# Five rotary-angle steps of VectorE at another place in its fixed order, in a hybrid attention block on eight cores

## The diff under test

In VectorE's first list the five steps `ang:0` to `ang:4` are taken from the places among blocks 0 to 2 and put behind the steps `s:12`, `s:13`, `s:14`, `s:15` and `s:16`. The step `s:0`, the low part of block 0, is put ahead of `wq:0,0`, which squares a part of chunk 0. No operation is added, removed or altered; the lists of the other engines are the same (that of SYNC only stands at another place in the text). In the diff, lines that differ only because the text flows anew are kept, as the list is one string.

```diff
--- before.py
+++ after.py
@@ -163,13 +163,13 @@
         s:29 r1:30 wh:6,0 x:31 kev:24 wh:6,1 zx:23 c:22 ue:5,1 wh:6,2 c:23 s:30 wh:6,3 r1:31 kev:25 zx:24 s:31 kev:26
         ue:5,3 c:24 zx:25 zx:26 kev:27 c:25 c:26 zx:27 c:27""",
     "VECTOR": """
-        r0:0 r2:0 wq:0,0 s:0 wq:0,1 ang:0 te:0 ws:0 r0:1 wh:0,0 wh:0,1 wh:0,2 wh:0,3 r2:1 ang:1 s:1 r0:2 ang:2 r2:2 te:1
-        ang:3 s:2 ang:4 ue:0,1 r0:3 te:2 r0:4 r2:3 r2:4 r0:5 s:3 r2:5 te:3 s:4 s:5 up:0 ue:0,3 te:4 ws:1 wh:1,0 wh:1,1
-        wh:1,2 wh:1,3 r0:6 ar:0 r0:7 r2:6 s:6 a:0 r0:8 ar:1 r2:7 r0:9 z:0 l:0 s:7 a:1 r2:8 z:1 l:1 ue:1,1 ar:2 s:8 a:2
-        r2:9 ws:2 ar:3 s:9 z:2 wh:2,0 r0:10 r0:11 wh:2,1 wh:2,2 a:3 l:2 r2:10 wh:2,3 z:3 ar:4 ue:1,3 r0:12 s:10 r2:11
-        a:4 l:3 r2:12 z:4 s:11 r0:13 r0:14 ar:5 a:5 ue:2,0 l:4 r0:15 z:5 ar:6 s:12 l:5 a:6 ws:3 z:6 ar:7 wh:3,0 r2:13
-        ue:2,2 r0:16 l:6 s:13 wh:3,1 wh:3,2 a:7 wh:3,3 z:7 l:7 ar:8 ue:3,0 r2:14 a:8 s:14 ar:9 z:8 r2:15 r2:16 r0:17
-        r0:18 l:8 a:9 s:15 ue:3,2 r2:17 z:9 l:9 ws:4 r0:19 s:16 wh:4,0 wh:4,1 ar:10 r0:20 a:10 wh:4,2 wh:4,3 s:17 ar:11
+        r0:0 r2:0 s:0 wq:0,0 wq:0,1 te:0 ws:0 r0:1 wh:0,0 wh:0,1 wh:0,2 wh:0,3 r2:1 s:1 r0:2 r2:2 te:1 s:2 ue:0,1 r0:3
+        te:2 r0:4 r2:3 r2:4 r0:5 s:3 r2:5 te:3 s:4 s:5 up:0 ue:0,3 te:4 ws:1 wh:1,0 wh:1,1 wh:1,2 wh:1,3 r0:6 ar:0 r0:7
+        r2:6 s:6 a:0 r0:8 ar:1 r2:7 r0:9 z:0 l:0 s:7 a:1 r2:8 z:1 l:1 ue:1,1 ar:2 s:8 a:2 r2:9 ws:2 ar:3 s:9 z:2 wh:2,0
+        r0:10 r0:11 wh:2,1 wh:2,2 a:3 l:2 r2:10 wh:2,3 z:3 ar:4 ue:1,3 r0:12 s:10 r2:11 a:4 l:3 r2:12 z:4 s:11 r0:13
+        r0:14 ar:5 a:5 ue:2,0 l:4 r0:15 z:5 ar:6 s:12 ang:0 l:5 a:6 ws:3 z:6 ar:7 wh:3,0 r2:13 ue:2,2 r0:16 l:6 s:13
+        ang:1 wh:3,1 wh:3,2 a:7 wh:3,3 z:7 l:7 ar:8 ue:3,0 r2:14 a:8 s:14 ang:2 ar:9 z:8 r2:15 r2:16 r0:17 r0:18 l:8 a:9
+        s:15 ang:3 ue:3,2 r2:17 z:9 l:9 ws:4 r0:19 s:16 ang:4 wh:4,0 wh:4,1 ar:10 r0:20 a:10 wh:4,2 wh:4,3 s:17 ar:11
         r2:18 r0:21 z:10 ue:4,0 r2:19 l:10 a:11 z:11 ar:12 l:11 s:18 r2:20 a:12 ar:13 ws:5 z:12 s:19 a:13 ar:14 l:12
         r0:22 z:13 wh:5,0 r0:23 l:13 a:14 ue:4,2 s:20 ar:15 z:14 wh:5,1 l:14 r2:21 a:15 z:15 r2:22 r0:24 r0:25 s:21
         ar:16 r2:23 l:15 s:22 a:16 wh:5,2 z:16 s:23 l:16 ar:17 a:17 r2:24 z:17 l:17 ar:18 s:24 r0:26 a:18 r2:25 wh:5,3
@@ -198,6 +198,10 @@
 
 
 ORDER = {
+    "SYNC": """
+        wl:8,0 wl:8,1 wl:8,2 wl:8,3 wl:9,0 wl:9,1 wl:9,2 wl:9,3 wl:10,0 wl:10,1 wl:10,2 wl:10,3 ot:0 ot:1 wl:11,0
+        wl:11,1 wl:11,2 xo:0 wl:11,3 ot:2 xo:1 wl:12,0 wl:12,1 wl:12,2 wl:12,3 wl:13,0 wl:13,1 wl:13,2 wl:13,3 xo:2 xo:3
+        end:0 end:1 end:2 end:3""",
     "TENSOR": """
         g:6,0 g:6,1 stt:0 wr:7 stp:0 T:-1 T:0 g:6,2 Z:0 S:0 g:6,3 g:7,0 g:7,1 GS:0 KT:0 P:0 GO:0 INC:0 T:1 wr:8 V:0
         g:7,2 S:1 Z:1 g:7,3 g:8,0 P:1 g:8,1 g:8,2 wr:9 GS:1 KT:1 V:1 T:2 GO:1 INC:1 g:8,3 Z:2 S:2 g:9,0 g:9,1 GS:2 P:2
@@ -223,10 +227,6 @@
     "POOL": """
         fac:0 n3:0 fac:1 n3:1 fac:2 n3:2 ye:0,0 fac:3 ye:0,1 n3:3 ye:0,2 ye:1,0 ye:1,1 ye:1,2 ye:0,3 ye:1,3 fe:0 fe:1
         fe:2 fe:3""",
-    "SYNC": """
-        wl:8,0 wl:8,1 wl:8,2 wl:8,3 wl:9,0 wl:9,1 wl:9,2 wl:9,3 wl:10,0 wl:10,1 wl:10,2 wl:10,3 ot:0 ot:1 wl:11,0
-        wl:11,1 wl:11,2 xo:0 wl:11,3 ot:2 xo:1 wl:12,0 wl:12,1 wl:12,2 wl:12,3 wl:13,0 wl:13,1 wl:13,2 wl:13,3 xo:2 xo:3
-        end:0 end:1 end:2 end:3""",
 }
 ORDER = {e: [(s.split(":")[0], *map(int, s.split(":")[1].split(","))) for s in o.split()] for e, o in ORDER.items()}
 OUT_BY_DMA = 3
```

## The program it belongs to

```python
def partial_rope(t, positions):
    half = ROPE_DIM // 2                                   # 8
    inv_freq = jnp.exp(-math.log(ROPE_THETA) * jnp.arange(half) * (2.0 / ROPE_DIM))
    ang = positions.astype(jnp.float32)[..., None] * inv_freq
    cos, sin = jnp.cos(ang)[:, :, None, :], jnp.sin(ang)[:, :, None, :]
    t1, t2 = t[..., :half], t[..., half:2 * half]
    rot = jnp.concatenate([t1 * cos - t2 * sin, t2 * cos + t1 * sin], axis=-1)
    ...
def hybrid_layer(x, positions, g_in, w_in, ...):
    h = rms_norm(x, g_in)
    proj = jnp.einsum('bsd,de->bse', h, w_in)
    qa, ka, va, za, qb, kb, vb, zb, a_lr, gate_a, gate_b = jnp.split(proj, split_points, axis=-1)
    qa, ka = partial_rope(qa, positions), partial_rope(ka, positions)
    oa = sliding_window_gqa_sinks(qa, ka, va, attn_sinks) * jax.nn.silu(za)
    log_a = jax.nn.log_sigmoid(a_lr @ w_alpha_up + b_alpha) / B_GATE_TEMP
    ob = gla_chunked(qb, kb, vb, log_a)                    # a running state over the whole sequence
    ...
    merged = jax.nn.sigmoid(gate_a) * ya + jax.nn.sigmoid(gate_b) * yb
    return x + jnp.einsum('bsd,de->bse', merged, w_o)
```

## Where the time went without the edit

| what | value |
|---|---|
| median of 3 runs | 596.79 us (594.58 to 619.03) |
| the profiled execution, its own time | 591.6 us |
| its span (slowest core) | 589.9 us |
| TensorE matmul busy | 537.3 us, 91% of the span |
| VectorE busy | 387.4 us, 66% |
| ScalarE busy | 379.1 us, 64% |
| TensorE busy in 15 to 30, 30 to 45, 45 to 60 us | 8.11, 11.86, 13.37 us |
| TensorE busy in 100 to 140, 140 to 180 us | 40.00, 40.00 us |
| VectorE busy in the same two | 21.52, 22.95 us |
| start and end on VectorE of `ang:0`, `ang:1`, `ang:2`, `ang:3`, `ang:4` | 13.02 to 13.90, 20.43 to 22.39, 23.99 to 26.05, 27.02 to 28.97, 30.22 to 32.95 us |

### Its profile

The page is one execution under the profiler, slowest core; times in us unless marked ns, Lnnn a source line. Parts: engine busy times, 40 slices in busy tenths (PEclk is TensorE's granted clock), DMA queues, the critical chain, the costliest instruction groups (busy, mean ns, idle before and its releaser), DMA issues. The chain is left out here.

```text
span 589.9 us, 9664 instructions; the slowest of 8 cores (576.4 to 589.9 us)
## 1 busy us (share of the span) xinstructions
PE 537.3 (91%) x3253; PEld 307.1 (52%) x3253; DVE 387.4 (66%) x1000; ACT 379.1 (64%) x922; POOL 138.5 (23%) x231
## 2 busy tenths in 40 slices
PE   1578999999999999999999899899989779799995
PEld 1365556655555656666564464654646344444442
DVE  3887575373384566753661568798988998785732
ACT  4987767544764746679722765868988587645522
POOL 2000303221123144436647101002020122202000
PEclk9999999999999999999999999999999899888887
DMA  7825957807637556866343002204061352233002
GB/s 192 274 65 157 224 134 188 206 1 172 156 103 213 119 97 144 179 179 143 63 71 117 2 0 53 92 3 141 2 179 36 109 142 49 96 110 140 1 39 104
DMA packets 77405, 66.30 MB, mean 112 GB/s; under 512 B 64838, under 2 KB 64940, under 8 KB 77356
## 3 DMA queue, kind: packets, MB, share of 16 engines
q1 hardware_dynamic: 77356, 65.69, 42.8%
HBM read 47.81 MB, written 2.10 MB: 85 GB/s over the span
## 5 line engine op out<-in xcount | busy, mean ns | idle before, releaser
L460 PE MATMUL bank<-wbuf,hTo 128*128 128x512 f16 x1248 | 287.6, 390 | 5.0 <-DVE wbuf L450 1.6
L460 PEld LDWEIGHTS bank<-wbuf,hTo 128*128 128x128 f16 x1248 | 123.7, 100 | 156.5 <-issue 37.2
L460 PE MATMUL bank<-wkey,hTr 128*128 128x272 f16 x648 | 79.5, 279 | 1.2 <-DMA hTr<-x 1.2
L450 DVE SCALAR_TENSOR_TENSOR wbuf<-stage,wgi,wbuf 128x512 f16<-128x512 f32 x104 | 74.9, 766 | 8.3 <-ACT wbuf L438 4.2
L823 PE MATMUL bank<-x,kw 128*128 128x512 f16 x336 | 79.2, 379 | 0.2 <-POOL kw L674 0.2
L460 PEld LDWEIGHTS bank<-wkey,hTr 128*128 128x128 f16 x648 | 62.6, 98 | 15.4 <-DMA hTr<-x 2.0
L392 ACT ACTIVATE wbuf<-stage,gain_in 128x512 f16<-128x512 f32 x72 | 50.9, 712 | 12.6 <-DMA stage<-w_chunks 7.3
L916 DVE SCALAR_TENSOR_TENSOR x<-xin,rstd,x 128x1024 f16<-128x1024 f32 x32 | 42.2, 1320 | 20.2 <-ACT x L702 19.7
L438 ACT ACTIVATE wbuf<-stage,wgi 128x512 f16<-128x512 f32 x68 | 44.8, 712 | 11.3 <-DVE wgi L423 9.7
L823 PEld LDWEIGHTS bank<-x,kw 128*128 128x128 f16 x336 | 32.1, 98 | 33.2 <-POOL kw L674 1.7
L702 ACT ACTIVATE x<-xin,rstd 128x1024 f16<-128x1024 f32 x32 | 36.5, 1142 | 16.3 <-PE bank L823 13.6
(11 more groups left out here) (284 smaller groups left out, 812.4 us busy)
## 6 DMA issues: line engine op xcount, KB each, us to landing
stage<-w_chunks SPq DMA_DIRECT2D x52, 512.0 KB, 7.4
xin<-x_blocks SPq DMA_DIRECT2D x32, 512.0 KB, 5.1
sg<-x_own SPq DMA_DIRECT2D x4, 512.0 KB, 6.3
out<-o SPq DMA_DIRECT2D x4, 512.0 KB, 2.6
proj<-w_keys SPq DMA_DIRECT2D x4, 272.0 KB, 7.1
brn<-g_final SPq DMA_DIRECT2D x1, 512.0 KB, 9.6
hTr<-x SPq DMA_TRANSPOSE x27, 5.0
up<-kw SPq DMA_DIRECT2D x3, 8.5 KB
```

Source lines behind the costliest of these rows:

```text
L450: last = dve.scalar_tensor_tensor(w[:, 1, k, :], raw(c)[:, k, :], wgi[:, c, k:k + 1], w[:, 0, k, :], ALU.mult, ALU.subtract)
L460: last = pe.matmul(o, lhs[:, l, k0 + k, :], rhs[:, r, k0 + k, cols], start=k == n == 0, stop=k == kn - 1 and n == 2)
```

## Forecast, written ahead of the run

The prediction took TensorE to bound the kernel from about 47 us on. From 596.8 us, minus 2.3 (front), plus 3.1 (stalls), minus 0.5 (absorbed) gave 597.1 us; it predicted 597.0 us, range 591 to 602.

## Measured

| kernel | median us | lowest to highest | runs |
|---|---|---|---|
| before | 595.92 | 594.58 to 619.03 | 6 |
| changed | 627.6 | 617.86 to 634.1 | 6 |

The account below looks back on a forecast made before the run.

Parts of the forecast that it names:

- The front: Start of the kernel: without the rotary steps VectorE refines earlier and TensorE's next projection starts earlier; minus 2.3 us.
- The two steps without idle time: Rotary steps after block 13 (1.96 us) and last (2.73 us): TensorE stalls of 0.8 and 2.3 us, plus 3.1 us.
- the three other steps: Later stretch: rotary steps falling into VectorE's idle time (5.1 and 3.3 us) and another gap, so no stall was counted.
- The 0.5 us that later waits would absorb: After the moved steps: later waits on ScalarE and DMA may absorb some of the added time; minus 0.5 us.
- the sum itself: Whole kernel: 596.8 - 2.3 + 3.1 - 0.5 = 597.1 us, no difference.
- strongest way to slower: Whole kernel: the front gives nothing and all 9.6 us of moved work stall TensorE, 606 us; slower had chance 0.04.

Follow-up runs that it names:

- the long gap alone: Changed kernel with only its second rotary step moved behind block 14, so the 2.2 us wait stays: median 622.98 us, ratio 1.0463 to the kernel before.

## Afterwards

### Why the prediction was wrong

The main cause of the outcome: the last rotary step, 2.7 us of VectorE work put where VectorE had no idle time, made TensorE wait 2.24 us in the middle of its dense stretch, and behind that gap the granted clock fell to 0.81 for some 161 us. A gap made in the old kernel by 13 unused VectorE operations, with nothing moved, gave 623.78 us against 594.7 us; the changed kernel with its long gap and its shorter one closed gave 593.21 us against 595.87 us. On one of the three chips of the experiments the same inserted gap cost only 3.9 us, as the clock stayed up there in five of six executions.

Point by point:

- **The front, forecast at minus 2.3 us: the mechanism was right, the size 1.81 us on the core that set the time and 3.11 us on core 4.** With the rotary steps gone from the front TensorE's second projection starts 3.06 us earlier on core 0. The third waits 2.82 us for a ScalarE copy that stands behind squares of chunk 1; ScalarE as the next limit was forecast. What was not: behind this wait core 0 stood at the 1.2 GHz level (0.50) for over 3 us, so the third projection took 4.58 us, where it took 2.95 us on core 4, whose clock stayed up. That is 1.6 us, more than the 0.5 us that are missing. The prediction also held that the low part of block 0, put ahead of the squares, is worth nothing. That is not settled: the first projection starts at 17.30 instead of 17.86 us, but the first angle step left the same stretch and a block of x landed earlier, and no run took these apart. The 1.81 us contain it.
- **The two steps without idle time, forecast at 0.8 and 2.3 us of TensorE's waiting: measured 0.95 and 2.24 us.** The slack, the time by which VectorE's result was ready ahead of its use in the kernel before, gave both to 0.15 us. No wait of TensorE comes from the three other steps, as forecast.
- **The 0.5 us that later waits would absorb: not seen; there was a loss in its place.** On core 4, whose clock stayed up, the front's 3.11 us and the waits of 0.95 and 2.24 us add up to 0.1 us later. The first transpose of the second phase came 1.0 us later and the end 1.8 us later. Where these further 1.7 us arise stays open.
- **The step that failed: the sum itself, which counted a wait of 2.3 us as 2.3 us.** The prediction priced every stretch at the clock of the kernel before, although TensorE bounds the kernel and so any loss of clock moves the end one for one. On the chip the wait cost its 2.24 us and then 25.3 us of low clock on core 0, the slowest of the profiled execution. The prediction's strongest way to slower, all 9.6 us of the moved work exposed, gave 606 us and is of the same kind: it stretched the waits and left the clock alone.
- **What the page had to offer and was not used.** The profiled execution of the kernel before has cores 0 to 3 at mean clocks of 0.965 to 0.972 and cores 4 to 7 at 0.983 to 0.993. On core 0 of it the clock stands at 0.81 from about 521 us to the end, and ahead of that lie two waits of TensorE, 2.97 us before 511.41 and 0.68 us before 515.49. That sequence, a gap, a restart, a fall some microseconds later, is what the change then made in the dense stretch. It is a warning and no rule: on the same core waits of 2.41 us before 438.55 and 3.60 us before 463.50 had no fall to 0.81 behind them, and cores 4 to 7 have waits of the same kind and keep their clock. Still, a risk of this kind deserved more than the chance of 0.04 that the prediction gave to slower.

TensorE at 0.81 is between its two ordinary levels, 1.2 and 2.4 GHz: 0.81 of 2.4 is 1.95 GHz. The Trainium skill, "TensorE: Matmul & The Clock Gate", Part 1, in the section "Seeing it yourself", tells of such a state: a limit on peak current that takes a whole die to 13/16 of its clock within about 5 to 20 us of a third core of the die starting dense matmuls, and holds it while the load lasts. The traces agree on the level, on the delay (10 us from the restart at 175 us) and on the fall behind the gap as one of a die (cores 0 to 3 in the changed kernel, 4 to 7 with the gap in the old one). On another fall they do not: in one execution with the long gap alone cores 4 and 5 fell at 24 and 20 us, while cores 6 and 7 of their die did not before 387 us. Nor do they agree that it goes with dense load alone: all eight cores of the kernel before were 100% busy from 100 to 190 us at full clock, and on core 0 of the changed one the clock came back at 346 us while TensorE was still busy without a break. By that rule alone the kernel before would have been slow from its first dense stretch on, and its 190 to 340 us are at 1.00. The runs show that a pause put into the dense stretch sets the fall off, in most executions on two chips.

Left open: why a pause does it. No run measured current, and the cores' restarts were not moved apart. Also open is whether the short gap does less for its length or for its place, as the one run that put a short gap in the long one's place was made on a chip where even the long gap seldom brought the clock down. The short gap was not free: with it alone (and the new front) 11 of 24 executions on two chips went over 600 us, with no gap 1 of 21, with the kernel before 7 of 47.

### What to carry to other kernels

Where TensorE bounds an eight-core kernel, a wait put into its dense stretch can cost over ten times its length, so work moved off one engine's critical part has to go into idle time that the trace shows, step by step; with two of the five steps put into idle time 12 and 17 us further on, the kernel was 0.4% faster instead of 5% slower. Before pricing such a move, read the granted clock along the span of every core in the kernel before: a fall behind a gap there is a warning for the gaps that are added. And compare candidates on one chip, beside the kernel before, and look at all executions: one chip showed 4 us of a loss that was 29 us on another.

### What the runs showed of the hardware

- Behind the gap in the dense stretch the low clock lasted about as long each time, while TensorE went on without a break: 161 us in the changed kernel (185 to 346 us on core 0), from 186 to 346 us with the long gap alone, and 162 us with the gap in the old kernel. It is no fixed length: on two cores whose clock fell at 20 and 24 us it was back only at about 378 us, some 355 us later.
- Chips differ. With the same 2.35 us gap at the same place one chip had one execution of six over 600 us and a median of 588.38 us, another six of six and 623.78 us; the kernel before took 584.54 and 594.7 us there.
- In the traced execution of the changed kernel the fall behind the gap took the four cores of a die within 1 us, but that is not so of every fall. One in the front took only cores 4 and 5. In an execution of the changed kernel without a trace (623.68 us) cores 0 and 1 ended by 586.3 us and cores 2 and 3 at 619.7 and 621.9 us. The late one is not always shared either: in the profiled run of the changed kernel cores 0 and 1 are at 0.81 from about 547 us to their end and cores 2 and 3 are not, and they finish 7 to 12 us earlier.
- A gap of 2.3 to 2.8 us can cost nearly twice over even where the clock does not fall to 0.81: for 3 to 4 us behind it some cores ran at the 1.2 GHz level and others, with the same gap, did not. Behind the same wait of 2.82 us the same projection took 4.58 us on one core and 2.95 us on another.
